# Extra TensorE products ahead of four stages of a two-model transformer block kernel

### What does this kernel compute?

```python
# first model: FFN, then two branches, then FFN
x = x + 0.5 * _swiglu(_rmsnorm(x, ffn1_norm), ffn1_w_gu, ffn1_w_down)
h = _rmsnorm(x, mix_norm)
u_hy, u_rw, g_hy, g_rw = jnp.split(h @ w_in, split_at, axis=-1)
y_hy = _hyena_branch(u_hy, ...)     # implicit filters, their spectra, two gated long convolutions
y_rw = _rwkv7_branch(u_rw, ...)     # the scan: state S = S*w + sa*(kk*a) + v*k, forwards and backwards
merged = jax.nn.sigmoid(g_hy) * y_hy + jax.nn.sigmoid(g_rw) * y_rw
x = x + merged @ w_out
x = x + 0.5 * _swiglu(_rmsnorm(x, ffn2_norm), ffn2_w_gu, ffn2_w_down)

# second model: one mLSTM layer (8 heads, chunked), one latent-attention layer, each with an MLP
hh = mlstm_chunkwise(heads(q, A_QK_DIM), heads(k, A_QK_DIM), heads(v, A_V_DIM), i_pre, f_pre)
```

### Which lines change?

A helper `keep_clock` issues n products of 128x128 by 128x256 from constants into a given PSUM bank. It is called in the scan (after a new wait, for VectorE's first logs), before and after the scan's first products; ahead of the first product of the filter spectra; ahead of the long convolutions' first transposes and first transforms, and ahead of the transposes of units 2 and 3, behind a new wait; and in the mLSTM heads ahead of the wait for the tables and after the first two score products. In the dense stages the same products are only renamed.

```diff
+def keep_clock(nc, e, out, n):
+
+    for _ in range(n):
+        nc.tensor.matmul(out[:, 0:2 * P], e.ones[:, :], e.cols[:, 0:2 * P], start=True, stop=True)
...
-            def keep_clock(it, n):
+            def hold(it, n):
 
                 bank_free(it, 0)
-                for _ in range(n):
-                    nc.tensor.matmul(ps[:, it.banks[0], 0:2 * P], e.ones[:, :], e.cols[:, 0:2 * P], start=True, stop=True)
+                keep_clock(nc, e, ps[:, it.banks[0], :], n)
...
@@ hyena_spectra
         @block.tensor
         def _(pe):
+            keep_clock(nc, e, pk[:, 0, 0, :], 5)
             for o in range(2):
                 for t in range(TT):
...
@@ hyena_long_convs
+            keep_clock(nc, e, po[:, 0, :], 3)
             turn(0)
+            keep_clock(nc, e, po[:, 0, :], 2)
             forward(0, 0)
             forward(0, 1)
             for u in range(1, N):
+                if u >= 2:
+                    pe.wait_ge(even_out, M * (u - 1) + 1)
+                    keep_clock(nc, e, pf[:, 0, 0, :], 4)
                 turn(u)
                 forward(u, 0)
                 backward(u - 1, 0)
...
@@ rwkv_scan
             pe.wait_ge(loaded, 48)
+            pe.wait_ge(logs_done, 1)
+            keep_clock(nc, e, pc[0], 6)
             begin(0)
+            keep_clock(nc, e, pc[0], 6)
             for u in range(U):
...
@@ mlstm_heads
+            keep_clock(nc, e, pn[:, 1, :], 4)
             pe.wait_ge(loaded, 32)
             broadcast(0)
             scores(0)
             scores(1)
+            keep_clock(nc, e, pn[:, 1, :], 6)
             for n, (h, j) in enumerate(units):
```

More of the change, by code:

```diff
@@ L754, in _ @@
             owed = None
-            keep_clock(items[0], 4)
+            hold(items[0], 4)
             for st in steps:
@@ L781, in _ @@
                             if ahead_of and k + 1 < st.n:
-                                keep_clock(ahead_of, 1)
+                                hold(ahead_of, 1)
                     if ahead_of:
-                        keep_clock(ahead_of, 3)
+                        hold(ahead_of, 3)
                     spread_root(st)
                     if ahead_of:
-                        keep_clock(ahead_of, 3)
+                        hold(ahead_of, 3)
             if owed:
```

### Where does the old version spend its time?

One profiled execution on the slowest core, in us unless ns is written; L12 is line 12 of the kernel. 1 busy time (PEld: TensorE's weight loads), 2 busy tenths in 40 slices (PEclk: granted clock), 3 DMA queues, 4 the chain that ended last, 5 costly groups with the idle time before them and its releaser, 6 DMA issues. The chain is left out here.

```text
span 3069.4 us, 40812 instructions
## 1 busy us (share of the span) xinstructions
PE 2811.2 (92%) x17579; PEld 2206.9 (72%) x17579; DVE 1584.0 (52%) x2124; ACT 872.9 (28%) x1116; POOL 389.7 (13%) x368
## 2 busy tenths in 40 slices
PE   8999999687878899999999999699999659999997
PEld 6888876577754677788887864578887545688886
DVE  5555455666676744555545316563364545463342
ACT  3222234111134123322213323332222434432221
POOL 1111010211011101111100001121120100120110
PEclk9999999899989899999999988899999879999998
DMA  4555530000030023355553310223343200222321
GB/s 146 167 168 161 161 123 29 13 3 3 30 105 0 28 69 96 113 164 163 157 179 115 98 43 1 69 69 103 110 144 103 55 31 29 69 83 96 96 96 55
DMA packets 267300, 272.02 MB, mean 89 GB/s; under 512 B 12607, under 2 KB 248102, under 8 KB 266927
## 3 DMA queue, kind: packets, MB, share of 16 engines
q1 hardware_dynamic: 251760, 207.53, 22.1%
q0 software_dynamic: 15360, 61.87, 6.1%
HBM read 267.28 MB, written 2.10 MB: 88 GB/s over the span
## 5 line engine op out<-in xcount | busy, mean ns | idle before, releaser
L910 DVE TENSOR_TENSOR mix_wl<-ring_raw,mix_wh 128x2048 fp32r<-128x2048 f32 (+2 forms) x66 | 153.1, 2320 | 220.1 <-ACT mix_wh L802 220.0
L701 PE MATMUL mix_ps<-h_mix_hi,mix_wh 128*128 128x512 f32 x624 | 244.2, 391 | 0.0
L703 PE MATMUL mix_ps<-h_mix_lo,mix_wh 128*128 128x512 f32 x624 | 242.8, 389 | 0.0
L802 ACT ACTIVATE mix_wh<-ring_raw 128x2048 fp32r<-128x2048 f32 (+2 forms) x66 | 117.6, 1782 | 212.3 <-PE mix_ps L707 162.1
L701 PE MATMUL ffn_ps<-h_rw_hi,ffn_wh 128*128 128x512 f32 x448 | 175.3, 391 | 0.0
L703 PE MATMUL ffn_ps<-h_rw_lo,ffn_wh 128*128 128x512 f32 x448 | 174.3, 389 | 0.0
L910 DVE TENSOR_TENSOR mlp_wl<-ring_raw,mlp_wh 128x2048 fp32r<-128x2048 f32 (+1 forms) x38 | 96.7, 2545 | 131.3 <-ACT mlp_wh L802 131.3
L910 DVE TENSOR_TENSOR mlp_wl<-mlp_raw,mlp_wh 128x2048 fp32r<-128x2048 f32 x36 | 93.2, 2589 | 134.7 <-ACT mlp_wh L802 134.7
L707 PE MATMUL mix_ps<-h_mix_hi,mix_wl 128*128 128x512 f32 x624 | 154.2, 389 | 0.0
L701 PE MATMUL mlp_ps<-view,mlp_wh 128*128 128x512 f32 x384 | 150.1, 391 | 0.0
L703 PE MATMUL mlp_ps<-view,mlp_wh 128*128 128x512 f32 x384 | 149.5, 389 | 0.0
(11 more groups left out here) (569 smaller groups left out, 6228.0 us busy)
## 6 DMA issues: line engine op xcount, KB each, us to landing
ring_raw<-in_mlp_w SPq DMA_DIRECT2D x32, 1024.0 KB, 5.4
mlp_raw<-in_mlp_w SPq DMA_DIRECT2D x32, 1024.0 KB, 5.3
ffn_sraw<-in_ada_w POOLq DMA_DIRECT2D x34, 768.0 KB, 5.1
ffn_raw<-in_ffn_w_gu SPq DMA_DIRECT2D x44, 512.0 KB, 4.7
ring_raw<-in_ffn_w_gu SPq DMA_DIRECT2D x44, 512.0 KB, 4.8
mix_sraw<-in_ada_w POOLq DMA_DIRECT2D x22, 768.0 KB, 5.2
ring_raw<-in_w_in SPq DMA_DIRECT2D x14, 1024.0 KB, 5.5
ring_raw<-in_a_w_in SPq DMA_DIRECT2D x12, 1024.0 KB, 5.3
```

Source lines behind the costliest of these rows:

```text
L701: nc.tensor.matmul(ps[:, it.banks[t], :], w(h, k, t), xh[:, k, :], start=it.first and k == it.k0, stop=False)
L703: nc.tensor.matmul(ps[:, it.banks[t], :], w(h, k, t), xl[:, k, :], start=False, stop=False)
L802: nc.scalar.activation(slot(wh, it), slot(raw, it), ACT.Copy).then_inc(hi_ready, 1)
L910: nc.vector.tensor_tensor(slot(wl, it), slot(raw, it), slot(wh, it).bitcast(F32), ALU.subtract)\
```

### How long did it take before?

| | before |
|---|---|
| median of 3 runs | 3075.53 us (3072.86 to 3077.87) |
| profiled execution | 3071.64 us, span 3069.4 us |
| TensorE matmul busy | 2811.2 us, 92% |
| VectorE busy | 1584.0 us, 52% |
| ScalarE busy | 872.9 us, 28% |
| GpSimd busy | 389.7 us, 13% |
| mean granted TensorE clock | 0.959 of full |

### What did the forecast say?

Added products can only fill TensorE's gaps to hold its granted clock, or delay real work; TensorE paces the heads. 3.5 - 2.5 - 2.2 + 0.5 + 8 = 7.3 us less gives 3068 us, range 3059 to 3076.

### What happened to the run time?

The kernel needs nearly the same time, 0.26% less.

The changed kernel took 3067.13 us (median of 11 runs, 3064.07 to 3069.31) against 3075.53 us for the kernel before (median of 11 runs, 3070.33 to 3079.01). The ratio is 0.9974, with a 95% interval of 0.9965 to 0.9983: 8.4 us or 0.26% faster, outside noise but small.

A forecast was written before the change was run, and what follows sets the result against it.

The forecast's parts named there:

- 8 us won in the heads: mLSTM heads: products filling the waits for tables and first masked scores keep the clock up at the start, 8 us less.
- 0.7 us lost in the scan, the spectra and the long convolutions together: Stages outside the heads: scan 3.5 us less, spectra 2.5 more, long convolutions 2.2 more and 0.5 less.
- An added product: Price of one added TensorE product anywhere: 0.86 us at half clock, about 0.43 us at full.
- 12.6 us of full-speed work lost: mLSTM heads: TensorE at clock 0.59 and 0.78 loses 8.2 and 4.4 us of full-speed work.
- both waits: mLSTM heads: products filling waits for the tables and first masked scores should keep the clock up at the start.
- a later fall of the clock: mLSTM heads: the clock also falls later with no gap before it, so only 8 of 12.6 us counted.
- 3.5 us less was forecast: Scan: six products fit each of two gaps, first products run nearly twice as fast; 3.5 us less.
- 2.5 us more was forecast: Spectra: five half-clock products delay the first real one 4.3 us, an earlier clock returns some; 2.5 us more.
- 1.7 us more was forecast: Long convolutions: 2.2 us more from five products at the start, about 0.5 us less from third and fourth units together.
- The five products at the start: Long convolutions' start, after 4.78 us of idling: five products delay real work, 2.2 us more.
- The third unit's transform: Long convolutions: 6.76 us at half clock would about halve, 3 us less, of which VectorE takes back a part.
- the fourth unit's useless products: Long convolutions: the fourth unit had no gap, so its added products take back another 1.5 us.

### Why was the prediction right?

The forecast was 3068 us, 7.3 us less than before; measured were 3067.13 us, 8.4 us less. The direction, the size and the main cause were right. Several of the smaller terms were not, and the total hides that. The forecast counted 8 us won in the heads and 0.7 us lost in the scan, the spectra and the long convolutions together. In the traces the heads gave 10.5 us, and the kernel with everything but the heads' products took 0.12% longer than the kernel before, 3.7 us (0.6 to 6.8). The misses were on opposite sides and cancelled, so that the total came so close is in part luck. An added product was also priced a little low, at 0.86 us at half clock and 0.43 us at full; six of them took 5.49 us and 2.86 us, which is 0.92 and 0.48 us each.

**Main cause.** The gain is the mLSTM heads. TensorE sets their pace, and in the kernel before it worked there at a mean granted clock of 0.79; with the change it was 0.90, and the heads took 101.24 us from first to last matmul instead of 111.74 us. With the heads' ten products alone the kernel took 0.9968 of the time before (0.9957 to 0.9979); with everything but them 1.0012 (1.0002 to 1.0022). The forecast counted 12.6 us of full-speed work lost there between 1820 and 1860 us and 8 us to be won back; 10.5 us came back.

**It is the work in the added products that counts, for the most part.** With the same instructions cut to 2 columns the clock fell near the start and stayed at half for some 20 us; the heads took 107.96 us, and the kernel took 0.9987 of the time before (0.9976 to 0.9999), against 0.9968 with the full products. Whether the rest of that small gain is placement or chance is open.

**Which of the ten.** The forecast named both waits, for the tables and for the first masked scores, without telling them apart, and took it that a later fall of the clock, with no gap ahead of it, would stay in part. In the kernel before, that later fall was the dear part: it came at about 1828 us, and TensorE stood busy at half clock until about 1849 us. With the ten products it was gone. With only the six after the first scores the kernel took 0.9976 of the time before (0.9966 to 0.9985), although the clock had fallen at the start and the six ran for 5.49 us at half clock; so the gain doesn't need the gap ahead of the tables to be filled. With only the four ahead of the tables it took 0.9990 (0.9979 to 1.0002): the clock fell a few us later, in the next wait, which had grown to 2.15 us. In one trace of each the heads took 104.56 and 104.83 us, and the later fall was missing from both, as it was from the trace with products of 2 columns. So it is open which of the products ended it, and the six's lead over the four is likely but not shown. Why the same small products ran at full clock there in all these kernels and at half clock in the kernel before is not shown by these traces either.

**Scan: 3.5 us less was forecast; not found.** The products were thought to fit into two gaps. The first six ran at half clock, 5.15 us, and ended 1.3 us after the real products could have started: 14.31 us from the stage ahead to the first real one instead of 13.01 us. What followed ran at full clock (1.15 us a batch of 32 instead of 1.98 us), so by the first unit's transposes the scan was 1.24 us ahead. The two other kernels with these products were 1.1 and 1.2 us ahead there. But over its full length the scan took 287.90 to 296.18 us in five executions without added products and 289.31 to 293.43 us in three with them, so the 2.50 us between the traces of the kernel before and of the whole change are no evidence. With all but the heads' products in place the kernel was 0.12% slower, not faster.

**Spectra: 2.5 us more was forecast, 1.6 us measured** (68.34 to 69.98 us). The delay came as forecast. The gap ahead is the change of blocks, and products of the new block can't stand in it; the first real product came 6.30 us after the stage ahead instead of 3.18 us. The clock then gave back half of that: it was at 1.00 from 948 to 952 us, where it had been at 0.60. But with the five products left out and those of the scan kept, the stage took 69.67 us, since the half clock came later there and fell on real work, 0.50 from 952 to 956 us. So it is not shown that the five products cost the 1.6 us; against that kernel they cost 0.3 us.

**Long convolutions: 1.7 us more was forecast, 0.35 us measured**, and in other places than was said. The five products at the start were to cost 2.2 us; up to the end of the second unit's transform the stage took 33.22 us instead of 33.06 us, since the transform behind them took 7.07 us instead of 9.75 us. In the kernel without them and without the spectra's five the same point came after 32.09 us, so they cost between 0.2 and 1.1 us there. The third unit's transform went from 6.76 to 3.72 us as forecast, and with the fourth unit's useless products paid for, 1.3 us were won. Then the last products took 5.22 us instead of 3.72 us, in part at half clock, after a gap of 2.45 us that had done no harm before. Without the products at the two block starts that didn't happen, and the stage took 77.36 us.

**Not forecast at all:** in the one profiled execution latent attention, which was not changed, took 2.79 us more. In the other seven traces it took 83.55 to 83.69 us, so this belongs to that one execution.

The Trainium skill's page "TensorE: Matmul & The Clock Gate", in its section "Part 1: The HAM clock gate", says that TensorE's clock stands at 1.2 or 2.4 GHz according to how busy it has been of late, and that the point at which it changes differs between runs of the same kernel. The traces agree with the two levels and with the varying point: six products took 2.86 us and 5.49 us at the two levels, and the first six in the scan took 5.15, 5.44 and 4.22 us in three kernels whose scan has the same code. The section "HAM oscillation" of the same page of the Trainium skill lays falls of the clock to gaps between bursts of work. Here the costliest fall had none in the 8 us ahead of it: TensorE was busy for 4.00 us of each 4 us from 1824 us on, and the clock fell at about 1828 us.

### What carries over to other kernels?

Read the granted clock stretch by stretch wherever TensorE sets the pace with small products; here a mean of 0.79 over 112 us hid behind a busy share near 100%, and raising it to 0.90 was worth 10.5 us. Put extra products into a wait inside the stage that suffers, and price them at the clock they will really run at; behind a change of blocks they can only follow the gap, and no gain from them there was found. Take the groups apart afterwards: of the places in this change the ten products in the heads gave all the gain, the six behind the first scores alone gave a clear part of it, and without those at the two block starts the kernel was at least as fast (0.9962 of the time before, 0.9951 to 0.9974). Trace more than one execution before a difference of a few us in one stage is believed.

### What did the runs show of the hardware that had not been expected?

- A fall of the clock with no gap just ahead of it in TensorE's busy time, which lasted some 20 us while TensorE was busy throughout (0.55 and then 0.50 from 1828 to 1848 us in the kernel before). It came again, 4 us later with the rest of the program, in the kernel without the heads' products.
- The same gap with different effect: behind 2.45 us of waiting the last products of the long convolutions ran at clock 1.0 in the kernel without the products at the two block starts (3.72 us), and in the whole change the clock was at 0.57 (5.22 us). These two kernels differ only in those ten products.
- Executions of one and the same scan code differ by up to 8 us (287.90 to 296.18 us in the five kernels that leave the scan as it was). A stage table of two single traces can therefore show several us that the change didn't make.
